# Gate/up matrices of a mixture-of-experts layer moved in four parts instead of two

**Trace summary.** The page is one execution under the profiler, slowest core; times in us unless marked ns, Lnnn a source line. Parts: engine busy times, 40 slices in busy tenths (PEclk is TensorE's granted clock), DMA queues, the critical chain, the costliest instruction groups (busy, mean ns, idle before and its releaser), DMA issues.

```text
span 856.9 us, 12859 instructions
## 1 busy us (share of the span) xinstructions
PE 835.5 (98%) x4653; PEld 515.1 (60%) x4653; DVE 468.3 (55%) x1172; ACT 188.8 (22%) x280; POOL 85.4 (10%) x90
## 2 busy tenths in 40 slices
PE   7999999999999998999999999999999999999994
PEld 5876788777888887744444444454545454554543
DVE  6969899889111215734545454555555454445435
ACT  2210011101100004322232322222222222222223
POOL 1019800000010000100000000000000000000000
PEclk9999999999999999999999999999999999999998
DMA  8432344323689974299999999999999999999941
GB/s 318 147 123 99 123 148 148 124 99 103 150 300 362 379 281 196 84 410 420 418 420 420 420 419 421 420 421 420 420 420 421 419 422 420 419 420 419 421 188 50
DMA packets 50549, 262.05 MB, mean 306 GB/s; under 512 B 10504, under 2 KB 11272, under 8 KB 25296
## 3 DMA queue, kind: packets, MB, share of 16 engines
q1 hardware_dynamic: 45904, 252.88, 74.2%
q0 software_dynamic: 4608, 8.66, 2.8%
HBM read 267.10 MB, written 2.53 MB: 315 GB/s over the span
## 4 chain that ended last, share of the span: by engine, by line
PE 94%; DVE 3%; DMA 1%; issue 1%; ACT 1%; SPq 0%; ACTq 0%; DVEq 0%; POOLq 0%
PE banks L1086 34%; PE banks L1288 26%; PE banks L1325 13%; PE banks L1262 10%; PE banks L1237 3%; PE banks L1101 1%; PE banks L1154 1%; PE banks L1114 1%; PE banks L1267 1%; PE banks L1301 1%; PE banks L1117 1%; DMA ring<-w_front 1%; DMA low<-x_rows_dram,idx 0%; DVE cgb L898 0%; DVE xcb L866 0%
## 5 line engine op out<-in xcount | busy, mean ns | idle before, releaser
L1288 PE MATMUL banks<-high,low 128*64 128x512 f32 x848 | 226.9, 592 | 0.1
L1086 PE MATMUL banks<-xT,ring 128*128 128x264 f32 x768 | 181.9, 396 | 5.3 <-DMA ring<-w_front 5.3
L1086 PEld LDWEIGHTS banks<-xT,ring 128*128 128x128 f32 x768 | 146.2, 193 | 39.1 <-issue 8.8
L1288 PEld LDWEIGHTS banks<-high,low 128*64 128x64 f32 x848 | 74.6, 137 | 143.0 <-issue 140.7
L1010 DVE TENSOR_TENSOR xcb<-xcb,banks 128x264 f32<-128x264 f32 x256 | 93.4, 421 | 60.7 <-PE banks L1262 53.8
L1044 DVE SCALAR_TENSOR_TENSOR high<-banks,sml,low 128x1024 f32<-128x1024 f32 x31 | 39.8, 1283 | 124.2 <-ACT low L589 124.2
L1262 PE MATMUL banks<-xT,low 128*128 128x264 bf16 x744 | 92.6, 277 | 0.1
L1262 PEld LDWEIGHTS banks<-xT,low 128*128 128x128 bf16 x744 | 66.0, 98 | 42.7 <-issue 25.2
L1288 PE MATMUL banks<-ring,low 128*64 128x512 f32 x176 | 77.6, 593 | 0.0
L1325 PE MATMUL banks<-high,mu 128*64 128x512 f32 x336 | 76.7, 598 | 0.0
L469 POOL DMA_INDIRECT low<-x_rows_dram,idx x32 | 31.9, 997 | 418.7 <-DVE idx L958 414.2
(11 more groups left out here) (264 smaller groups left out, 879.7 us busy)
## 6 DMA issues: line engine op xcount, KB each, us to landing
high<-w_gu SPq DMA_DIRECT2D x108, 1024.0 KB, 25.7
high<-w_dn SPq DMA_DIRECT2D x42, 1024.0 KB, 24.7
ring<-w_front SPq DMA_DIRECT2D x78, 512.0 KB, 3.2
ring<-w_gu SPq DMA_DIRECT2D x22, 1024.0 KB, 26.3
bgb<-w_dn SPq DMA_DIRECT2D x11, 1024.0 KB, 23.2
us<-w_dn SPq DMA_DIRECT2D x11, 1024.0 KB, 25.2
xT<-x_t SPq DMA_DIRECT2D x4, 264.0 KB, 3.8
o_y<-cgb SPq DMA_DIRECT2D x4, 264.0 KB, 2.1
```

Source lines behind the costliest of these rows:

```text
L1086: ins = pe.matmul(psum[:, 6 + n % 2, 0:T], ring[:, n % RING, k], rhs[:, k], start=(k == 0), stop=(k == KC - 1))
L1288: ins = pe.matmul(psum[SL * j:SL * j + SL, GU_BANK, :], xg[:, k, SL * j:SL * j + SL], gu[slots[j]][:, k], start=(k == 0), stop=(k == KC - 1))
```

**Timings so far.**

- median of 3 runs: 856.14 us (855.76 to 858.31)
- the profiled execution's own time: 858.65 us
- its span in the trace: 856.9 us
- TensorE busy: 835.5 us, 98% of the span
- VectorE, ScalarE busy: 468.3 us, 188.8 us
- HBM read: 267.10 MB
- granted TensorE clock, mean: 0.994

**Task.**

```python
def moe_ffn(x, w_router, router_bias, w_gate, w_up, w_down, ws_gate, ws_up, ws_down):
    t = x.reshape(-1, D)
    scores = jax.nn.sigmoid(t.astype(F32) @ w_router.astype(F32))
    ...
    h = jax.nn.silu(jnp.einsum('td,edf->tef', t, w_gate)) * jnp.einsum('td,edf->tef', t, w_up)
    routed = jnp.einsum('tef,efd->td', h * comb[..., None].astype(h.dtype), w_down)
    shared = (jax.nn.silu(t @ ws_gate) * (t @ ws_up)) @ ws_down
    return (routed + shared).reshape(bsz, L, D)
```

**Patch.** Each gate/up matrix is loaded, waited for and given back in four parts of two row chunks (512 KB each, 4 KB per partition) instead of two halves of four (1 MB each, 8 KB per partition). There are four load semaphores per slot instead of two. `gu_mid` counts three times in a visit instead of once. The shared expert's matmuls wait for all parts, as before. The down matrices are moved as before. A visit has 10 refill DMAs instead of 6 and 8 load waits of TensorE for gate/up weights instead of 4; the bytes are the same.

```diff
+GU_PARTS = 4
+QC = KC // GU_PARTS
...
-        gu_in = [[sem(f"gu_slot{i}_half{h}_loaded") for h in range(2)] for i in range(6)]
+        gu_in = [[sem(f"gu_slot{i}_part{h}_loaded") for h in range(GU_PARTS)] for i in range(6)]
...
                 def load_gu(s, w):
 
-                    for h in range(2):
-                        sp.dma_start(gu[s][:, HC * h:HC * h + HC], w[:, HC * 2 * F * h:HC * 2 * F * (h + 1)]).then_inc(gu_in[s][h], 16)
+                    for h in range(GU_PARTS):
+                        sp.dma_start(gu[s][:, QC * h:QC * h + QC], w[:, QC * 2 * F * h:QC * 2 * F * (h + 1)]).then_inc(gu_in[s][h], 16)
...
                 def refill(it, slots, experts):
 
-                    for h, through in enumerate((gu_mid, gu_done)):
-                        sp.wait_ge(through, it + 1)
+                    for h in range(GU_PARTS):
+                        if h < GU_PARTS - 1:
+                            sp.wait_ge(gu_mid, it * (GU_PARTS - 1) + (h + 1))
+                        else:
+                            sp.wait_ge(gu_done, it + 1)
                         for s, e in zip(slots, experts):
-                            sp.dma_start(gu[s][:, HC * h:HC * h + HC], w_gu[bass.ds(e, 1), :, HC * 2 * F * h:HC * 2 * F * (h + 1)].rearrange("o p f -> (o p) f")).then_inc(gu_in[s][h], 16)
+                            sp.dma_start(gu[s][:, QC * h:QC * h + QC], w_gu[bass.ds(e, 1), :, QC * 2 * F * h:QC * 2 * F * (h + 1)].rearrange("o p f -> (o p) f")).then_inc(gu_in[s][h], 16)
...
-                for h in range(2):
+                for h in range(GU_PARTS):
                     pe.wait_ge(gu_in[3][h], 16)
...
                         for j in range(2):
-                            if k % HC == 0:
-                                pe.wait_ge(gu_in[slots[j]][k // HC], loaded + (16 if slots[j] == 3 else 0))
+                            if k % QC == 0:
+                                pe.wait_ge(gu_in[slots[j]][k // QC], loaded + (16 if slots[j] == 3 else 0))
...
-                        if k == HC - 1:
+                        if k % QC == QC - 1 and k < KC - 1:
                             ins.then_inc(gu_mid, 1)
```

More of the change, by code:

```diff
@@ L273, in build @@
         xg_ready = sem("xg_ready")
-        gu_mid = sem("gu_first_half_done")
+        gu_mid = sem("gu_parts_done")
         gu_done = sem("gu_done")
```

**Forecast.** It took TensorE and the DMA queues as both full from 420 to 800 us; 15 us of later landing from 4 KB rows minus 6 us hidden made +9 us, so 865 us, range 856 to 881.

**Outcome.** Run time went up by 0.84%.

The changed kernel took 863.88 us (862.98 to 864.54, 4 runs) against 855.95 us before on the same chip: a ratio of 1.0084, 95% interval 1.0069 to 1.0099, 7.9 us slower.

What follows compares the result with a forecast made beforehand.

Steps and rivals of the forecast that it cites:

- two terms: Forecast sum: 15 us of later landing from 4 KB rows, minus about 6 us hidden by slack, giving +9 us.
- The direction and the cause: Whole kernel: nothing to win with TensorE and DMA queues full, 4 KB rows cost DMA time; slower 0.67, same 0.30, faster 0.03.
- The cost of the rows: Gate/up refills, two thirds of the bytes: 5% more for 4 KB rows over some 445 us, 15 us of later landing.
- upper bound of 10.7% from the gathers: Gathers with 4 KB rows and small packets: 10.7% more engine time per byte than the weight queue; would give +26 us.
- two stretches of the front part: Front part: gate/up rows at 423 GB/s, then mostly strips of 4 KB rows at 396, 6 to 7% more.
- The hidden part: Last visit: gate/up weights landed by 817.5 us, 3 to 5 us of slack, about 6 with quarters.
- The step under it: TensorE from 420 to 800 us: waited 0.9 us in all for gate/up weights, so finer waits win nothing.
- Waits, counts and more DMAs: TensorE and SyncE: more semaphore traffic costs nothing that shows.

**Why the prediction was right, by two terms that both missed.**

- **The direction and the cause held.** The forecast was that nothing could be won, as TensorE and the DMA queues were both full, and that rows of 4 KB instead of 8 KB would make the full queues slower by a few per cent and the kernel about 9 us slower. It became 7.9 us slower (863.88 against 855.95 us). The main cause is the row size: with halves, six DMAs a visit, and all waits as before, but each half in rows of 4 KB, the queues moved 412 GB/s, as in the changed kernel, against 420 before, and the time was 866.15 us against 858.18. With rows of 2 KB it was 397 GB/s and 883.11 us. Each added packet takes about 9.4 ns of a DMA engine, by both.
- **The page on it.** The Trainium skill, page "DMA: Bandwidth & Descriptors", section "Why small descriptors are slow (HBM only)", gives each packet a fixed overhead of about 3 cycles. That there is a fixed extra agrees with the runs. Its size here is the 9.4 ns of the runs, and none of them shows what it is made of.
- **The cost of the rows was mis-sized.** The prediction took 5% more per gate/up byte. It chose this under an upper bound of 10.7% from the gathers, which have small packets beside their 4 KB rows, and under 6 to 7% from two stretches of the front part, 4 and 3 us long. Measured over the full queues it is 3% (0.30 us a visit on 9.99 us for 4.19 MB). For the landing of the last weights that is 445 us x (420 / 412 - 1) = 8.6 us instead of 15; in the traces the DMAs ended 9.5 us later (823.6 and 833.1 us, from the bytes of the last stretches).
- **The hidden part was mis-sized too.** It was put at 6 us: 3 to 5 us between the landing of the last visit's gate/up weights and their use, and the rest by quarters. The landing had been put at 817.5 us; but 5 us of down weights before the end of the DMAs at 823.6 us gives 818.6, and in the trace the last of these weights landed at 821.0 us, where TensorE needed them at 820.9. So this slack was nothing. About 2 us was hidden (9.5 us of later DMA, 7.55 us of later down matmuls), of which quarters gave some 1.2 us: from the first gate/up matmul to the last took 471.2 us with rows of 4 KB in halves and 470.0 us in quarters, in one execution of each.
- **That the number came out near is luck.** The sum was 15 - 6 = 9 us. Both terms were too large, and the errors went against each other: 9.5 us of later DMA, of which 2 us was hidden, gives the 7.55 us of the traces.
- **The step under it failed.** The prediction said that TensorE hardly waits for weights, from an idle time of 0.9 us put down to the gate/up DMAs. That was one of two rows: the gate/up weights of the other slots (`ring`) had 0.5 us beside it. And not all of a late weight's wait shows as idle time. The kernel before was already bound by DMA at its end. Its gate/up stretches, 7.03 us when undisturbed, took up to 7.89 us from visit 25 on, 2.6 us in excess. With a sixth of the refill bytes left out it took 853.62 us instead of 856.25, and every stretch from visit 1 on was down to 7.04 us.
- **How the loss arises, which the prediction left out.** A visit costs TensorE 14.50 us and the queues 15.67 us before, 15.97 us after. The weights of three pairs of experts are there or on their way when the visits begin, so that the loads have a lead on TensorE. Every visit eats 1.17 us of it before, 1.47 us after, and 2.07 us with rows of 2 KB (16.57 us a visit). The waits begin at visits 25, 21 and 14, which puts the lead at 29 to 31 us in all three, an estimate from these numbers. From then on the time is that of the queues: in the changed kernel a visit takes 16.0 us on the mean from visit 21 to the last, where the queues' time is 15.97 us. In visits 25 to 30 TensorE has 0.8 us more work of its own (a chunk of the shared expert), which covers part of it.
- **Waits, counts and more DMAs cost nothing, as predicted.** With the same down-matrix bytes left out, the changed kernel took 852.99 us and the one before 853.62. And with rows of 4 KB the full queues moved 412 GB/s with six DMAs a visit and with ten.

**What to carry to other kernels.**

Where DMA queues stay full for hundreds of microseconds, splitting a transfer along its contiguous row costs time for each packet, and a lead of the loads only delays the moment at which it shows: compare bytes a step over the measured rate with the engine's own time a step, and divide the lead by the difference (here 15.97 and 14.50 us). An idle-time row near zero doesn't show that an engine has its data in time; look at the length of the same stretch of work, visit by visit. Finer give-back is worth something only if it keeps the contiguous row, and here it was worth about 1 us against 9.

**What the runs showed of the hardware that was not expected.**

- With DMAs of 64 partitions on the weight queue, 8 KB rows and 1 MB split in two, full queues moved 245 GB/s instead of 420 (DMA share 1.02), and the kernel took 1240.96 us. With only the down refills on 64 partitions it took 963.08 us, although a sixth of the refill bytes was left out; the full queues of its profiled execution, which took 990.53 us, moved 268 GB/s. The Trainium skill, page "DMA: Bandwidth & Descriptors", section "The descriptor swizzle", has partitions 0 to 63 reached by the even SBUF ports and 64 to 127 by the odd ones. A DMA over one half would then use half the ports. If that halved its rate, two thirds of the bytes at 210 GB/s and the rest at 420 would give about 255 GB/s in the first kernel, near its 245. In the second kernel the 1.05 MB of down weights at 210 and the other 4.48 MB of a visit at 412 would give about 350 GB/s, well above its 268. So half the ports would explain the first and not the whole of the second, and no run here looked at the ports themselves.
- A refill of gate/up weights landed 27.0 us after its issue before and 18.4 us after, at nearly the same rate, so the queue held about 11 MB and then 7.6 MB. A limit by the number of packets and not by bytes would do that: they are about 1,750 and 1,840 (24,673 and 37,971 packets in the 380 us). But with rows of 2 KB it was 17.8 us and about 2,740 packets (58,522 in the 380 us), and with rows of 4 KB in halves 21.1 us against the 18.4 us of quarters. What limits the queue stays open. SyncE waited 158 us in all for TensorE to give gate/up and down slots back before and 31 us after. One issue of gate/up weights took 1.88 us (median) in the kernel before and 0.33 us in the same kernel with fewer bytes, so the full queue holds SyncE at the issue. With a DMA share of 1.01 and 1.02 the engines had work throughout, and the held issues themselves cost nothing that shows.

```profile
high<-w_gu SPq DMA_DIRECT2D x84, 1024.0 KB, 27.0
```

```profile
high<-w_gu SPq DMA_DIRECT2D x160, 512.0 KB, 18.4
```

The two rows are of the DMA issues from 420 to 800 us, of the kernel before and after: count, size of each, median us from issue to landing.
